# One stage in place of two at the start: setup of constants and norm of the input

## What was changed

`setup_phase` and `norm_phase` become one stage, `opening_phase`. The loads of x stand first on the queue of SyncE, ahead of the one-hot table and the other constants; the positions and frequencies stand first on the queue of ScalarE. VectorE computes the angles before the first row scaling, `cond` between the two scalings, copies the bias rows after the third split, and finishes lambda and the rotary tables after the last split. On TensorE the four bias matmuls follow the first group of transposes and write PSUM banks 4 to 7. ScalarE takes tanh between the fourth and the fifth square, and exp and sine after the eighth. One barrier and one clearing of semaphores fall away; the bodies of the norm are those of before.

```diff
--- before.py
+++ after.py
@@ -162,11 +162,10 @@
                    bias_ready=nc.alloc_semaphore("bias_ready"))
         first = ctx.enter_context(ExitStack())
         env["cos_sin"] = sb("cos_sin_t", [P, T, 2, HD], c=first)
-        setup_phase(nc, a, env)
         hs = ExitStack()
         hh, hl = both_halves(nc, hs)
         early = early_chunks(nc, a, hs, "w_in", 0, 2048)
-        norm_phase(nc, env, a["x"], env["g_cols"][:, 0, :], hh, hl, early)
+        opening_phase(nc, a, env, a["x"], env["g_cols"][:, 0, :], hh, hl, early)
         for l in range(DEPTH):
             hs, hh, hl, early = first_layer(nc, a, env, l, hs, hh, hl, early, a["x"] if l == 0 else env["xcur"],
                                             env["xcur"])
@@ -176,7 +175,8 @@
         hs.close()
 
 
-def setup_phase(nc, a, env):
+def opening_phase(nc, a, env, x_from, gain_cols, hh, hl, early):
+
 
     TWO_PI = 2 * math.pi
 
@@ -186,6 +186,7 @@
     LIMIT = 3.1415925
     ROUND = 1.5 * 2 ** 23
     H = HD // 2
+    Q = T // 2
     with ExitStack() as c:
         def sb(name, shape, dt=F32):
             return c.enter_context(nc.sbuf_tensor(unique(name), shape, dt))
@@ -206,26 +207,39 @@
         turns = sb("turns", [P, T, H])
         red = sb("reduced", [P, 2, T, H])
         trig = sb("trig", [P, 2, T, H])
-        ps, ident = env["ps"], env["ident"]
+        xt = sb("n_x", [P, T, D])
+        sq = sb("n_sq", [P, 2, D])
+        full = sb("n_full", [P, 2, BANK])
+        ss = sb("n_ss", [P, T])
+        var = sb("n_var", [P, T])
+        rstd = sb("n_rstd", [P, T])
+        ps, ident, nhalf = env["ps"], env["ident"], env["nhalf"]
         with Phase(nc) as ph:
-            (zeroed, cond_in, lam_loaded, pos_in, bias_in, kept_in, mult, copied, stored, bent, dotted, exped, reduced,
-             waved, own) = [ph.sem(n) for n in (
-                 "zeroed", "cond_in", "lam_loaded", "pos_in", "bias_in", "kept_in", "mult", "copied", "stored", "bent",
-                 "dotted", "exped", "reduced", "waved", "own")]
+            (zeroed, made, cond_in, lam_loaded, pos_in, bias_in, kept_in, mult, copied, stored, bent, dotted, exped,
+             reduced, waved, own) = [ph.sem(n) for n in (
+                 "zeroed", "made", "cond_in", "lam_loaded", "pos_in", "bias_in", "kept_in", "mult", "copied", "stored",
+                 "bent", "dotted", "exped", "reduced", "waved", "own")]
+            x_in = ph.sems_of("x_in", T)
+            (sums, var_ready, rstd_ready, rows_ready, turned, gained, hi_done, lo_done) = [ph.sem(n) for n in (
+                "sums", "var_ready", "rstd_ready", "rows_ready", "turned", "gained", "hi_done", "lo_done")]
 
             @ph.block.sync
             def _(sp):
+                for t in range(T):
+                    sp.dma_start(xt[:, t, :], x_from[t * P:(t + 1) * P, :]).then_inc(x_in[t], 16)
                 sp.dma_start(onehot[:, :], a["onehot"]).then_inc(bias_in, 16)
                 sp.dma_start(relb[:, :], a["rel_bias"]).then_inc(bias_in, 16)
+                sp.dma_start(env["g_cols"][:, :, :], a["pre_norm_g"]).then_inc(kept_in, 16)
                 for e in range(2):
                     sp.dma_start(env["cos_sin"][:, :, e, :],
                                  a["cos_sin"][e].rearrange("(t p) d -> p t d", p=P)).then_inc(kept_in, 16)
-                sp.dma_start(env["g_cols"][:, :, :], a["pre_norm_g"]).then_inc(kept_in, 16)
                 sp.dma_start(env["b_ada_cols"][:, :, :, :].rearrange("p l e k -> p l (e k)"),
                              a["b_ada_cols"]).then_inc(kept_in, 16)
                 for e, name in enumerate(("q_norm_g", "k_norm_g")):
                     sp.dma_start(env["qk_gain"][:, :, e, :], a[name].unsqueeze(0).broadcast_to([P, DEPTH, HD])).then_inc(
                         kept_in, 16)
+                for ch, (tile, sem) in enumerate(early.slots):
+                    sp.dma_start(tile, early.weights(ch)).then_inc(sem, 16)
                 sp.wait_ge(copied, 4)
                 sp.dma_start(env["bias_rows"].ap(), rows[:, :]).then_inc(stored, 16)
                 sp.wait_ge(stored, 16)
@@ -234,15 +248,29 @@
             @ph.block.gpsimd
             def _(pool):
                 nc.gpsimd.memset(ident[:, :], 0.0).then_inc(zeroed, 1)
+                nc.gpsimd.memset(nhalf[:, :], -0.5).then_inc(made, 1)
+                pool.wait_ge(zeroed, 1)
+                nc.gpsimd.affine_select(out=ident[:, :], in_=ident[:, :], compare_op=ALU.not_equal, fill=1.0,
+                                        base=0, pattern=[[-1, P]], channel_multiplier=1).then_inc(made, 1)
                 nc.gpsimd.memset(env["ones_mean"][:, :], 1.0 / P)
                 nc.gpsimd.memset(env["ones"][:, :], 1.0)
-                nc.gpsimd.memset(env["nhalf"][:, :], -0.5)
-                pool.wait_ge(zeroed, 1)
-                nc.gpsimd.affine_select(out=ident[:, :], in_=ident[:, :], compare_op=ALU.not_equal, fill=1.0,
-                                        base=0, pattern=[[-1, P]], channel_multiplier=1)
+                pool.wait_ge(made, 1)
+                for h in range(2):
+                    pool.wait_ge(var_ready, h + 1)
+                    nc.gpsimd.tensor_tensor(rstd[:, h * Q:(h + 1) * Q], var[:, h * Q:(h + 1) * Q],
+                                            nhalf[:, 0:1].broadcast_to([P, Q]), ALU.pow).then_inc(rstd_ready, 1)
 
             @ph.block.scalar
             def _(act):
+                def square(t):
+                    act.wait_ge(x_in[t], 16)
+                    if t >= 2:
+                        act.wait_ge(sums, t - 1)
+                    nc.scalar.activation(sq[:, t % 2, :], xt[:, t, :], ACT.Square,
+                                         accum_out=ss[:, t:t + 1]).then_inc(sums, 1)
+
+                act.dma_start(pi[:, :], a["positions_2"]).then_inc(pos_in, 16)
+                act.dma_start(freq[:, :], bcast_rows(a["inv_freq"])).then_inc(pos_in, 16)
                 act.dma_start(cin[:, :], a["c_2"]).then_inc(cond_in, 16)
                 act.dma_start(lam_in[:, :, :, :].rearrange("p l a d -> p l (a d)"),
                               a["diff_lambda"].rearrange("l a d -> l (a d)").unsqueeze(0).broadcast_to(
@@ -250,38 +278,67 @@
                 act.dma_start(consts[:, :, :],
                               a["layer_constants"].unsqueeze(0).broadcast_to([P, DEPTH, 2])).then_inc(lam_loaded, 16)
                 act.dma_start(g_in[:, :], a["diff_subln_g"]).then_inc(lam_loaded, 16)
-                act.dma_start(pi[:, :], a["positions_2"]).then_inc(pos_in, 16)
-                act.dma_start(freq[:, :], bcast_rows(a["inv_freq"])).then_inc(pos_in, 16)
+                for t in range(Q):
+                    square(t)
                 act.wait_ge(cond_in, 16)
                 nc.scalar.activation(cth[:, :], cin[:, :], ACT.Tanh, scale=0.5).then_inc(bent, 1)
+                for t in range(Q, T):
+                    square(t)
                 act.wait_ge(dotted, 1)
                 nc.scalar.activation(dots[:, :, :], dots[:, :, :], ACT.Exp).then_inc(exped, 1)
                 for e in range(2):
                     act.wait_ge(reduced, e + 1)
                     nc.scalar.activation(trig[:, e, :, :], red[:, e, :, :], ACT.Sin).then_inc(waved, 1)
+                act.wait_ge(kept_in, 96)
+                for u in range(2 * K):
+                    h, k = divmod(u, K)
+                    act.wait_ge(turned, u + 1)
+                    if u >= 2:
+                        act.wait_ge(lo_done, u - 1)
+                    nc.scalar.activation(full[:, u % 2, :], ps[:, u % 4, :], ACT.Identity,
+                                         scale=gain_cols[:, k:k + 1]).then_inc(gained, 1)
 
             @ph.block.tensor
             def _(pe):
-                pe.wait_ge(bias_in, 32)
-                for n in range(4):
-                    nc.tensor.matmul(ps[0:A_HEADS, n, :], relb[:, :], onehot[:, n * BANK:(n + 1) * BANK],
-                                     start=True, stop=True).then_inc(mult, 1)
+                pe.wait_ge(made, 2)
+                for u in range(2 * K):
+                    h, k = divmod(u, K)
+                    pe.wait_ge(rows_ready, (h + 1) * Q)
+                    if u >= 4:
+                        pe.wait_ge(gained, u - 3)
+                    for j in range(Q):
+                        mm = nc.tensor.transpose(ps[:, u % 4, j * P:(j + 1) * P],
+                                                 xt[:, h * Q + j, k * P:(k + 1) * P], ident[:, :])
+                    mm.then_inc(turned, 1)
+                    if u == 0:
+                        pe.wait_ge(bias_in, 32)
+                        for n in range(4):
+                            nc.tensor.matmul(ps[0:A_HEADS, 4 + n, :], relb[:, :], onehot[:, n * BANK:(n + 1) * BANK],
+                                             start=True, stop=True).then_inc(mult, 1)
 
             @ph.block.vector
             def _(dve):
                 step = Steps(dve, own)
-                for n in range(4):
```

(63 more changed lines are left out.)

## What the kernel has to compute

```python
def rms_norm(x, g):
    xf = x.astype(jnp.float32)
    y = xf * lax.rsqrt(jnp.mean(xf * xf, axis=-1, keepdims=True) + EPS)
    return (y * g.astype(jnp.float32)).astype(x.dtype)

def rope_tables(positions):
    inv_freq = ROPE_THETA ** (-jnp.arange(0, HEAD_DIM, 2, dtype=jnp.float32) / HEAD_DIM)
    ang = positions.astype(jnp.float32)[..., None] * inv_freq
    return jnp.cos(ang), jnp.sin(ang)

def first_block(x, rel_bias, pre_norm_g, w_in, ...):
    for l in range(DEPTH):
        h = rms_norm(x, pre_norm_g[l])
        proj = h @ w_in[l]
        ...
        bias = rel_bias[t5_bucket(kpos[None, :] - qpos[:, None])]
        lam = jnp.exp(jnp.sum(lp[0] * lp[1])) - jnp.exp(jnp.sum(lp[2] * lp[3])) + lam_init
        ...

def second_block(x, c, positions, ...):
    cos, sin = rope_tables(positions)
    cond = jax.nn.silu(c)
    ...
```

## Baseline

| | |
|---|---|
| time, median of 3 runs | 3290.66 us (3290.53 to 3294.51) |
| profiled execution, its own time | 3288.39 us |
| profiled execution, span | 3286.6 us |
| TensorE busy | 2760.0 us (84% of the span) |
| VectorE busy | 2161.8 us (66%) |
| ScalarE busy | 1588.7 us (48%) |
| GpSimd busy | 1119.0 us (34%) |
| TensorE mean granted clock | 0.924 of full speed |

### Profiler output for the unedited kernel

The page is one execution under the profiler, slowest core; times in us unless marked ns, Lnnn a source line. Parts: engine busy times, 40 slices in busy tenths (PEclk is TensorE's granted clock), DMA queues, the critical chain, the costliest instruction groups (busy, mean ns, idle before and its releaser), DMA issues. The chain is left out here.

```text
span 3286.6 us, 40834 instructions
## 1 busy us (share of the span) xinstructions
PE 2760.0 (84%) x13680; PEld 2198.7 (67%) x13680; DVE 2161.8 (66%) x4046; ACT 1588.7 (48%) x3077; POOL 1119.0 (34%) x965
## 2 busy tenths in 40 slices
PE   5999788798979997879988888795889688894878
PEld 3877566677868774657876676674767575673766
DVE  5372387687434625868865359997767358997866
ACT  3221276588422114747853227653854226662861
POOL 0000177455001004755520004782631003782631
PEclk9999899899989997989998899897989899997999
DMA  3343210100324321010032101110031100110022
GB/s 107 112 137 100 81 38 7 39 1 27 115 71 141 122 61 52 26 39 1 1 109 77 48 17 29 39 36 23 1 116 71 58 20 23 39 42 23 1 84 77
DMA packets 90749, 181.90 MB, mean 55 GB/s; under 512 B 12552, under 2 KB 27912, under 8 KB 90504
## 3 DMA queue, kind: packets, MB, share of 16 engines
q1 hardware_dynamic: 74124, 150.69, 14.2%
q10 hardware_dynamic: 16416, 28.61, 2.9%
HBM read 149.87 MB, written 33.33 MB: 56 GB/s over the span
## 5 line engine op out<-in xcount | busy, mean ns | idle before, releaser
L679 PE MATMUL ps<-w_hi,hh 128*128 128x512 f32 (+1 forms) x640 | 241.8, 378 | 27.7 <-DVE w_lo L564 15.6
L1261 POOL TENSOR_SCALAR a_prob<-a_prob,a_ratio 128x1024 f32<-128x1024 f32 x64 | 71.9, 1123 | 514.5 <-DVE a_ratio L1220 511.7
L1683 PE MATMUL ps<-o_w_hi,hh 128*128 128x512 f32 x512 | 212.9, 416 | 38.1 <-DVE o_w_lo L1607 38.1
L679 PE MATMUL ps<-w_lo,hh 128*128 128x512 f32 (+1 forms) x640 | 240.9, 376 | 0.0
L679 PE MATMUL ps<-w_hi,hl 128*128 128x512 f32 (+1 forms) x640 | 240.2, 375 | 0.0
L2123 DVE TENSOR_SCALAR_CACHE_REDUCE select_rows<-masks,select_cuts 128x640 bf16<-128x640 f32 (+7 forms) x268 | 233.7, 878 | 4.5
L1683 PE MATMUL ps<-o_w_lo,hh 128*128 128x512 f32 x512 | 207.3, 405 | 0.0
L1683 PE MATMUL ps<-o_w_hi,hl 128*128 128x512 f32 x512 | 206.5, 403 | 0.0
L958 POOL TENSOR_SCALAR b_prob<-b_prob,b_recip 128x1024 f32<-128x1024 f32 x128 | 144.1, 1126 | 176.5 <-DVE b_recip L923 173.9
L1663 POOL TENSOR_TENSOR o_rstd<-o_rstd,nhalf 128x1 f32<-128x1 f32 x56 | 46.7, 833 | 429.0 <-DVE o_rstd L1544 246.8
L2267 PE MATMUL ps<-hh,w_hi 128*128 128x512 f32 x384 | 155.9, 406 | 38.0 <-POOL w_lo L2233 25.5
(11 more groups left out here) (350 smaller groups left out, 8224.6 us busy)
## 6 DMA issues: line engine op xcount, KB each, us to landing
w_early<-in_w_in SPq DMA_DIRECT2D x108, 256.0 KB, 2.8
ada_w<-in_w_ada ACTq DMA_DIRECT2D x96, 256.0 KB, 2.7
w_raw<-in_w_in SPq DMA_DIRECT2D x84, 256.0 KB, 2.8
xcur<-aq SPq DMA_DIRECT2D x16, 512.0 KB, 4.1
y<-xcur SPq DMA_DIRECT2D x16, 512.0 KB, 4.1
a_bias<-bias_tiles SPq DMA_DIRECT2D x8, 960.0 KB, 4.9
bq<-in_w_out SPq DMA_DIRECT2D x12, 512.0 KB, 4.2
closing_rows<-in_w_out SPq DMA_DIRECT2D x12, 512.0 KB, 4.5
```

What stands on the lines that cost most here:

```text
L679: mm = nc.tensor.matmul(o, lhs, rhs, start=(k == 0 and i == 0), stop=(k == K - 1 and i == 2))
L1683: mm = nc.tensor.matmul(o, lhs, rhs, start=(k == 0 and i == 0), stop=(k == K - 1 and i == 2))
```

## On the chip

Run time stayed within half a per cent, down by 0.22%.

With both timed side by side the changed kernel took 3287.7 us (median of 20) and the kernel before 3294.2 us: a ratio of 0.9978 with a 95% interval of 0.9971 to 0.9985, or 5 to 10 us less, about 7 us in the middle. Timed again in a later set (11 runs against 20) the ratio was 0.9987, 0.9978 to 0.9996. So the kernel became faster, by less than the 11.5 us that were forecast. The profiled execution has a span of 3278.5 us against 3286.6 us, but it was the fastest of the twenty, so the gain in the whole is read from the medians and not from the two spans.

What follows compares the result with a forecast made beforehand. A serial opening of loads, ScalarE squares and VectorE passes was taken as the bound; VectorE ending at 44.3 us plus handover put the first projection matmul at about 48 us, 11.5 us saved: 3279.2 us, range 3274.5 to 3284.5 us.

Steps and rivals of the forecast that it cites:

- the sum: Opening's added-up times: first projection matmul at about 48 us instead of 59.67 us, 11.7 us less, rounded to 11.5 us.
- this wait of the second group: TensorE opening: bias matmuls, 6.98 us behind the first transposes, make the second group wait until about 23 us.
- the first transposes at 15.5 us: TensorE opening: possible at 13.6 us after early input loads, put at 15.5 us for competing small loads and angle chain.
- the angle arithmetic hides in the waits: VectorE opening: the angle arithmetic itself adds no time, as it fits into the waits.
- the strongest way to the other side: One-hot table behind 4 MB of input lands near 22 us; every split shifts 6 us, kernel takes 3285.5 us.
- the second scaling: VectorE's second row scaling in the norm: at about 19 us, then no longer the limit.
- From the first transposes to the second group: TensorE opening: first transposes at 15.5 us, second group waiting behind the bias matmuls until about 23 us.
- From the second group to the second split: Opening from 23 us: 1.3 us for transposes and gain.
- Splits: VectorE opening: 15 splits of 1.07 us, 16.1 us.
- four copies: Bias row copies inside the VectorE stream: four of 0.68 us, 2.7 us.
- leftovers: VectorE passes that now follow the splits: about 1.2 us, ending at 44.3 us.
- From the last VectorE pass to the projection: Handover at the stage's end: 2.85 us plus an estimated 0.8 us for twice as many semaphores cleared.

## Looking back

### Why the prediction was wrong

**What was forecast.** 11.5 us less (3279.2 us, 3274.5 to 3284.5), from a start of the first projection matmul at 48 us instead of 59.67 us. The direction was right. In the timing beside the kernel before it was 3287.7 us, some 7 us less (ratio 0.9978, 0.9971 to 0.9985), and that start was at 52.17 us.

**Where the 8.5 us between 3279.2 and 3287.7 us come from.** The start of the projection came 4.2 us later than forecast; that is the error of the sum, and the next paragraphs are on it. Another 3.5 us are the base and no step of the reasoning: the 11.5 us were taken off 3290.66 us, the median of three executions of the kernel before, and the median of twenty, of which those three are the first, is 3294.19 us. The remaining 0.8 us are that the medians lie 6.5 us apart where the starts lie 7.5 us apart, less 0.2 us of rounding. Without the draw of the base the changed kernel would have come out near 3284.2 us, just inside the range; the sum would have been off by the same 4.2 us.

**The main cause of what was measured.** The stages ahead of the first projection are a serial chain of loads and passes, and the change shortens it by 7.5 us: loading x at 0.79 us instead of 21.82 us lets x land while the constants are made, and setup work runs beside the norm. The squares still wait for x in the changed kernel (1.08 us for the last tile), but the last one starts at 17.20 us instead of 34.42 us. That the early load is the larger part was shown by keeping the two old stages and only issuing the loads of x in the first: the projection then started at 54.23 us, 5.4 us earlier. The rest of what merging could give is mostly eaten by one thing, the four bias matmuls, 6.98 us in a block behind the first transposes, for which VectorE idles 4.48 us. With one matmul each behind later groups of transposes the start came at 47.21 us; with the tables loaded ahead of x and the block, just as slow, ahead of the transposes, at 47.31 us. Both give back 4.9 us: the block's place costs that much. The prediction had this wait of the second group right, and had priced it in.

**The step that failed: the first transposes at 15.5 us.** It was said that the angle arithmetic hides in the waits; 1.9 us were allowed for slower loads and a late angle chain together, and the work on lambda, which the diff also puts ahead of the first row scaling on VectorE, was put at nothing. Measured were 18.98 us, 3.5 us later. The frequencies landed at 7.29 us, the angles took until 12.84 us, the loads of lambda and the sub-norm's gain held VectorE for 1.01 us more and the work on them for 0.87 us, and only then, at 14.72 us, came the first row scaling, although the four squares it needs had ended at 11.83 us. With only lambda moved behind the scaling the transposes came 1.90 us earlier; with the scaling ahead of both the angles and lambda they came at 16.15 us, 2.83 us earlier. So 2.8 of the 3.5 us are VectorE's program order, two thirds of it lambda and one third the angles. The rest is slower loads: issue to landing of an x tile took 9.1 us instead of 6.5 us, and from the first issue of x to the end of the fourth square it was 11.0 us instead of 8.6 us, 2.4 us more where 1.9 us had been allowed. Work hides only if its own inputs are there early enough: VectorE runs its instructions in program order, and its wait for a load of 1 KB held the scaling behind it.

**Why mending that step alone gives little.** The one-hot and bias tables queued behind 4 MB of x; their late landing, "near 22 us", had been named as the strongest way to the other side. They landed at 19.0 us, 1 us before the first transposes ended, so in the changed kernel they held nothing, but they forbid a bias block before then. With lambda moved behind the scaling the block waited 1.07 us for the table, and the start moved by 0.76 us of the 1.90 us. With the scaling ahead of all of it the start moved by 1.25 us, as the second scaling was then pushed back to 26.6 us. Two chains were nearly tied (20.0 and 19.0 us); an earlier table alone was not tried. With the matmuls spread the table still took 12.8 us to land and the start came at 47.21 us all the same: the late table costs something only where a block needs it. The Trainium skill (DMA: Bandwidth & Descriptors, Queues, rings and completion order) says that each DMA engine takes turns between the queues it has work for, and that within one queue descriptors start in order. The traces agree: the bias table took 13.3 us behind x on one queue and 3.2 us ahead of it, and the frequencies on the other queue 6.0 us.

**The other terms.** From the first transposes to the second group 7.5 us were forecast and 7.93 us measured. From the second group to the second split it took 1.88 us, where 1.3 us had been put in. Splits of 1.06 us, four copies in 2.47 us and 1.28 us of leftovers took 19.6 us together against 20.0 us. From the last VectorE pass to the projection it was 3.77 us against 3.65 us: the time from the last VectorE pass to the next stage's first issue was 2.34 us for a stage with 32 semaphores to clear, against 1.42 us with 16 and 1.37 us with 15. The second scaling, forecast to end at about 19 us, ended at 23.07 us; it was not the limit in the changed kernel, and became it once the block was out of the way. The errors are 3.5, 0.4, 0.6, -0.4 and 0.1 us, 4.2 us together, the 52.17 us less the 47.95 us of the sum.

**Is the start carried to the end?** Between the changed kernel and the one with the tables first the medians say yes: 5.4 us apart at the start, 5.0 us apart in the whole, with 2.9 to 8.7 us possible. Against the kernel before, all whole times came out somewhat under the start: 7.2 and 4.3 us (by the ratios) for 7.5 and 7.0 us, 3.9 us for the 5.4 us of the early load alone, 7.2 us for 12.5 us with spread matmuls, 9.2 us for 12.4 us with the tables first. Only the interval of the spread matmuls (3 to 11 us) excludes the full amount, but all five lie on the same side. They are no five independent signs, as all use the one start of the kernel before, 59.67 us; a loss of some us behind the opening is possible, is not shown, and would have an unknown cause. The trace shows where single executions move. First the same stretch, an attention stage, in the kernel before, then in the changed kernel (columns: window, length, busy us and instructions of each engine, granted clock, DMA share, GB/s):

```profile
3019.00:3175.00 156.00, 125.85 (x752) 104.20 (x752) 114.02 (x308) 121.75 (x277) 90.06 (x96) 0.97 0.02 8
```

```profile
3008.00:3167.00 159.00, 130.78 (x752) 108.81 (x752) 114.12 (x308) 121.90 (x276) 90.02 (x96) 0.93 0.02 8
```

The same 752 matmuls take 4.93 us more at a granted clock of 0.93 instead of 0.97, and the stretch takes 3 us longer, with VectorE and ScalarE unchanged. Before it the changed kernel was 11 us ahead, behind it 7.9 us; earlier, between 326 and 594 us, it had won 3 us in the same way. Whether the shift of the opening systematically lowers the clock later was not tried.

### What to carry to other kernels

Loads that gate the longest chain go first, but a small table that a blocking instruction needs must not stand behind megabytes on the same queue: half a KB took 13.3 us there and 3.2 us ahead of it. List everything that a first link's engine does ahead of it, small work too: a 1 KB load and 0.87 us of arithmetic ahead of the first scaling cost its transposes 1.9 us. In an in-order engine, put independent work where the engine has nothing else to do, in idle time before the chain or one piece at a time between its links; one block of 7 us cost 4.9 us behind the first link and nothing ahead of it. When two chains meet with ends 1 us apart, find both before you price the removal of one.

### What the hardware showed beyond that

- The squares of the kernel before ran 1.28 us apart with no wait on a load shown after the first; with x loaded during the setup they ran 1.04 us apart, 8 squares in 8.4 us instead of 10.1 us. That they were paced by x is told by the rate: 512 KB in 1.28 us is 410 GB/s, what the DMA moved in that stretch. A wait of 0.2 us between two instructions need not be shown as one.
- The same eight matmul instructions on the bias table took 0.87 us each in a block behind one group of transposes or ahead of all, and 0.51 us each in pairs between later groups, with a granted clock of 1.00 in the record each time. The column alone does not tell how long a matmul will take there.
- Behind 4 MB of x and the small pieces of the rotary table, the issue of one 16 KB load took 10.02 us on SyncE's queue, where it had taken 0.44 us before. It took 8.7 to 10.8 us in all six traces in which x stands ahead of it on that queue, and 0.95 us with x on ScalarE's queue; what the issue waits for isn't shown:

```profile
8.24 10.02 SPq L236 DMA_DIRECT2D b_ada_cols<-in_b_ada_cols  x1
```

- All that follows on that queue was issued late, the gains of the other norm at 18.30 us among it; ScalarE, which waits for all six of these constants although it needs only one, could start its first gain pass only at 22.43 us. That cost nothing here, as VectorE was scaling until 23.07 us.
